# Expert weights of a mixture of experts in a ring of twelve slots, gate and up columns in one unit, and the last three experts combined on TensorE

**Profile.** One profiled execution on the slowest core, in us unless ns is written; L12 is line 12 of the kernel. 1 busy time (PEld: TensorE's weight loads), 2 busy tenths in 40 slices (PEclk: granted clock), 3 DMA queues, 4 the chain that ended last, 5 costly groups with the idle time before them and its releaser, 6 DMA issues.

```text
span 1827.3 us, 26693 instructions
## 1 busy us (share of the span) xinstructions
PE 1710.1 (94%) x10070; PEld 1128.5 (62%) x10070; DVE 554.1 (30%) x873; ACT 462.4 (25%) x651; POOL 131.1 (7%) x229
## 2 busy tenths in 40 slices
PE   6989998988999887879999999999999999999992
PEld 6989997957999787765444444444444444444441
DVE  5654444664444558232111111111111111111102
ACT  4344443543444354421111111111111111111110
POOL 3000000000000006100000000000000000000001
PEclk9989999978999989578999999999999999999996
DMA  9545552513555433106999999999999999999994
GB/s 358 184 145 187 187 183 98 189 66 104 186 185 189 167 106 126 47 23 243 423 422 422 422 422 422 423 423 422 422 422 422 422 422 423 422 422 422 422 421 163
DMA packets 78466, 528.92 MB, mean 289 GB/s; under 512 B 10720, under 2 KB 10837, under 8 KB 16341
## 3 DMA queue, kind: packets, MB, share of 16 engines
q1 hardware_dynamic: 71856, 517.19, 70.8%
q0 software_dynamic: 6512, 11.09, 1.8%
q10 hardware_dynamic: 52, 0.02, 0.0%
HBM read 520.26 MB, written 8.00 MB: 289 GB/s over the span
## 4 chain that ended last, share of the span: by engine, by line
PE 80%; DMA 9%; DVE 4%; ACT 2%; POOL 2%; issue 2%; SPq 0%; POOLq 0%; DVEq 0%; ACTq 0%
PE ps L1644 22%; PE ps L1653 11%; PE ps L226 11%; PE ps L227 10%; PE ps L228 10%; DMA raw<-in_moe_units 8%; PE ps L1663 6%; PE ps L1669 6%; ACT work L339 1%; DMA raw<-in_conv_units 1%; ACT w_hi L209 1%; PE ps L1355 1%; DVE h L408 1%; PE ps L1338 1%; POOL work L1303 0%
## 5 line engine op out<-in xcount | busy, mean ns | idle before, releaser
L1644 PE MATMUL ps<-raw,work 128*64 128x512 f32 x2048 | 490.1, 601 | 3.5 <-issue 0.8
L213 DVE TENSOR_TENSOR w_lo<-raw,w_hi 128x2048 fp32r<-128x2048 f32 (+2 forms) x110 | 246.8, 2245 | 240.0 <-ACT w_hi L209 239.5
L1644 PEld LDWEIGHTS ps<-raw,work 128*64 128x64 f32 x2048 | 130.6, 136 | 248.0 <-issue 158.3
L226 PE MATMUL ps<-xT_hi,w_hi 128*128 128x256 f32 x960 | 274.4, 286 | 4.5 <-DVE xT_lo L396 4.5
L227 PE MATMUL ps<-xT_lo,w_hi 128*128 128x256 f32 x960 | 273.8, 285 | 0.0
L228 PE MATMUL ps<-xT_hi,w_lo 128*128 128x256 f32 x960 | 273.6, 285 | 0.0
L209 ACT ACTIVATE w_hi<-raw 128x2048 fp32r<-128x2048 f32 (+2 forms) x110 | 206.4, 1876 | 238.3 <-PE ps L228 233.0
L1653 PE MATMUL ps<-raw,work 128*64 128x512 f32 x1024 | 234.3, 599 | 2.4 <-DMA raw<-in_moe_units 1.8
L226 PEld LDWEIGHTS ps<-xT_hi,w_hi 128*128 128x128 f32 x960 | 186.7, 194 | 5.9 <-issue 5.0
L1669 PEld LDWEIGHTS ps<-cst,work 128*128 128x128 f32 x1024 | 123.9, 191 | 103.8 <-issue 103.8
L227 PEld LDWEIGHTS ps<-xT_lo,w_hi 128*128 128x128 f32 x960 | 186.6, 194 | 0.8
(11 more groups left out here) (310 smaller groups left out, 1440.7 us busy)
## 6 DMA issues: line engine op xcount, KB each, us to landing
raw<-in_moe_units SPq DMA_DIRECT2D x384, 1024.0 KB, 12.4
raw<-in_ffn_units SPq DMA_DIRECT2D x66, 1024.0 KB, 4.7
raw<-in_conv_units SPq DMA_DIRECT2D x16, 1024.0 KB, 10.6
raw<-in_win_units SPq DMA_DIRECT2D x9, 1024.0 KB, 4.7
raw<-in_wo_units SPq DMA_DIRECT2D x4, 1024.0 KB, 4.7
raw<-in_wout_units SPq DMA_DIRECT2D x4, 1024.0 KB, 4.7
y_slots<-work POOLq DMA_DIRECT2D x124, 32.0 KB, 4.9
raw<-in_uq_units SPq DMA_DIRECT2D x4, 576.0 KB, 3.6
```

Of the source, the lines that this page charges most:

```text
L213: dve.tensor_tensor(w_lo[:, u % SPLIT, 0:n], raw[:, u % RAW, 0:n], w_hi[:, u % SPLIT, 0:n].bitcast(F32), ALU.subtract).then_inc(s("raw_rea ...
L226: pe.matmul(out_ap, stat_hi, mov_hi, start=first, stop=False, skip_group_check=True)
L1644: last = pe.matmul(ps[CAP * half:CAP * half + CAP, b, :], xstat[pair_buf][:, 4 * q + k, CAP * par:CAP * par + CAP], w[:, k, :], start=q == ...
```

**Starting point.**

| what | value |
|---|---|
| timed runs, median (lowest to highest) | 1826.57 us (1815.58 to 1826.85) |
| profiled execution, its own time | 1828.95 us |
| its span | 1827.3 us |
| PE busy, share of the span | 1710.1 us, 94% |
| DVE, ACT, POOL busy | 554.1, 462.4, 131.1 us |
| mean granted TensorE clock | 0.950 |
| expert weights | 384 transfers of 1024 KB, 12.4 us from issue to landing (median) |

**Computes.**

```python
NE, TOP_K, D_EXPERT, D_MODEL, SEQ = 64, 2, 512, 1024, 256
h = first_block(x, ...)        # short convolution, dense FFN, latent attention, dense FFN
h = h + mixer(rms_norm(h))     # gated linear attention and grouped-query attention

def hier_moe(x, w_group, b_group, w_expert, b_expert, w_gate, w_up, w_down):
    """Top-1 expert group, then top-2 experts within it; SwiGLU experts. x: (B,T,D)."""
    ...                        # gate, expert_id: two experts of one group for each token
    def run_block(args):
        xb, e = args
        h = jax.nn.silu(xb @ w_gate[e]) * (xb @ w_up[e])
        return h @ w_down[e]
    ys = lax.map(run_block, (xs, blk_expert)).reshape(P, D)
    y = jnp.zeros((N, D), x.dtype).at[slot_tok].add(ys * slot_gate[:, None])

out = rms_norm_2(h + hier_moe(rms_norm_2(h, norm2_gain), ...), final_gain)   # all float32
```

**Change tried.** The memory of `raw`, `w_hi` and `w_lo` becomes one ring of twelve slots for the expert weights; the dense layers still see the three old tensors in it. The first twelve units of the experts are asked for as soon as the slots' last readers in the dense layers are done. Every unit of gate and up now holds two input chunks of gate and of up: gate's sum goes to the lower half of a PSUM bank and up's to the upper half, so one copy by ScalarE and four transposes stand in the place of two copies and eight `fold` matmuls. The last three experts' outputs aren't stored: TensorE multiplies them by a one-hot matrix with the gates in it and adds them up in PSUM, and VectorE adds that to `h`. The four gathers wait for 61 experts' stores only, and VectorE adds their rows ahead of the last expert's product.

```diff
+RING = RAW + 2 * SPLIT
+RING_AT = 16512
...
-    raw = sb("raw", [P, RAW, UNIT])
-    w_hi = sb("w_hi", [P, SPLIT, UNIT], F32R)
-    w_lo = sb("w_lo", [P, SPLIT, UNIT], F32R)
+    ring = sb("ring", [P, RAW + 2 * SPLIT, UNIT])
+    raw = ring[:, 0:RAW, :]
+    w_hi = nc.alloc_sbuf_tensor_at("w_hi", [P, SPLIT, UNIT], F32R, offset=RING_AT + RAW * UNIT * 4)
+    w_lo = nc.alloc_sbuf_tensor_at("w_lo", [P, SPLIT, UNIT], F32R, offset=RING_AT + (RAW + SPLIT) * UNIT * 4)
+    assert nc.lookup_mloc(ring).addr == RING_AT
...
-    MU = U_MOE
-    STEP = U_MOE + 4
-    assert NE % 2 == 0 and RAW == 6
+    T_BANK, Y_BANK = 2, 3
+    assert NE % 4 == 0 and RING == 12
...
+    def slot_of(c):
+
+        k = c % RING
+        if k < RAW:
+            return (U_MOE + k) % RAW
+        return RAW + SPLIT * (k % 2) + (U_WOUT + 1 + (k - RAW) // 2) % SPLIT
+
+    def turn_of(at, c):
+
+        r, i = at
+        return r * (MOE_UNITS // RING) + i * 2 + (c // RING + 1)
+
...
     def moe_sp(sp):
+        def one(src, c, r, i):
+
+            if isinstance(r, int) and isinstance(i, int) and c < RING:
+                if c < RAW:
+                    sp.wait_ge(s("raw_read"), U_MOE + c - RAW + 1)
+                else:
+                    sp.wait_ge(s("used"), U_WOUT + 2 + (c - RAW) // 2)
+            else:
+                sp.wait_ge(s("moe_read"), r * MOE_UNITS + i * RING + (c - RING + 1))
+            sp.dma_start(ring[:, slot_of(c), :], src[0]).then_inc(s(f"moe_full{c % RING}"), 16)
+
+        def expert(e, c, r, i):
+            for q in range(6):
+                one(moe_unit(q, e if q < 4 else e - 1), c + q, r, i)
+
         def one_round(r):
             for q in range(4):
-                load(sp, MU + q, moe_unit(q, 0), r * NE)
-            with sp.Fori(0, NE - 1) as i:
-                for q in range(6):
-                    load(sp, MU + 4 + q, moe_unit(q, i + 1 if q < 4 else i), r * NE + i)
+                one(moe_unit(q, 0), q, r, 0)
+            for e in range(1, 3):
...
-        def unit(u, g):
-            pe.wait_ge(s(f"raw_full{u % RAW}"), g * 16 + 16 * (u // RAW + 1))
-            return raw[:, u % RAW, :]
-
-        def up_like(u, g, b, pair_buf, par, q):
-
-            w = unit(u, g).rearrange("p (k c) -> p k c", k=4)
-            for k in range(4):
-                half = k % 2
-                last = pe.matmul(ps[CAP * half:CAP * half + CAP, b, :], xstat[pair_buf][:, 4 * q + k, CAP * par:CAP * par + CAP], w[:, k, :],
-                                 start=q == 0 and k < 2, stop=q == 1 and k >= 2, skip_group_check=True)
-            last.then_inc(s("raw_read"), 1)
-
-        def down(u, g, b, q):
-
-            w = unit(u, g).rearrange("p (k c) -> p k c", k=2)
+        def unit(at, c):
+            pe.wait_ge(s(f"moe_full{c % RING}"), turn_of(at, c) * 16)
+            return ring[:, slot_of(c), :]
+
+        def up_like(at, c, b, pair_buf, par, q):
+
+            w = unit(at, c).rearrange("p (k s c) -> p k s c", k=2, s=2)
+            for k in range(2):
+                for half in range(2):
+                    last = pe.matmul(ps[CAP * half:CAP * half + CAP, b, :], xstat[pair_buf][:, 2 * q + k, CAP * par:CAP * par + CAP],
+                                     w[:, k, half, :], start=q == k == 0, stop=q == 3 and k == 1, skip_group_check=True)
+            last.then_inc(s("moe_read"), 1)
+
+        def down(at, c, q):
+
+            b = Y_BANK
+            w = unit(at, c).rearrange("p (k c) -> p k c", k=2)
             for k in range(2):
                 for half in range(2):
                     last = pe.matmul(ps[CAP * half:CAP * half + CAP, b, :], astat[:, 2 * q + k, :], w[:, k, 512 * half:512 * half + 512],
                                      start=q == k == 0, stop=q == k == 1, skip_group_check=True)
-            last.then_inc(s("raw_read"), 1)
+            last.then_inc(s("moe_read"), 1)
...
-        def fold(src, b, sem):
+        def turn(E):
+
+            pe.wait_ge(s("gu_read"), E + 1)
             for k in range(4):
-                last = pe.matmul(bank(b, CAP, CAP * k), wk(src + P * k, P), const("fold"), start=True, stop=True, skip_group_check=True)
-            last.then_inc(s(sem), 1)
-
-        def fold_g(E):
-            pe.wait_ge(s("g_read"), E + 1)
-            fold(GS, 4, "g_T")
-
-        def fold_u(E):
-            pe.wait_ge(s("u_read"), E + 1)
-            fold(US, 7, "u_T")
-
-        def step(e, E, g, pair, q, more):
+                last = pe.transpose(bank(T_BANK, P, P * k), wk(GU + P * k, P), ident)
+            last.then_inc(s("gu_T"), 1)
+
+        def turn_tail(r):
+
+            pe.wait_ge(s("tail_sel"), r + 1)
+            for i in range(TAIL):
+                for tt in range(TT):
+                    last = pe.transpose(bank(6 + i // 2, P, (i % 2) * T + P * tt), wk(SG_TAIL + 256 * i + P * tt, P), ident)
+            last.then_inc(s("tail_T"), 1)
+
+        def combine(r, i, G):
+
+            if i == 0:
+                pe.wait_ge(s("tail_st"), r + 1)
+            pe.wait_ge(s("y_out"), G + 1)
+            for tt in range(TT):
+                for half in range(2):
+                    rows = slice(CAP * half, CAP * half + CAP)
+                    last = pe.matmul(bank(4 + 2 * tt + half), work[rows, ST_AT[i] + P * tt:ST_AT[i] + P * tt + P],
+                                     work[rows, YS[(NP + i) % 2]:YS[(NP + i) % 2] + 512], start=i == 0, stop=i == TAIL - 1,
+                                     skip_group_check=True)
+                if i == TAIL - 1 or tt == 1:
+                    last.then_inc(s("combined"), 1)
+
+        def step(e, E, g, pair, q, gy, more, at):
             buf, par = q // 2 % 2, q % 2
+            c = 6 * q - 2
             if par == 0:
                 pe.wait_ge(s("xa"), pair + 1)
                 pe.wait_ge(s("xd"), pair + 1)
-            up_like(STEP, g, 0, buf, par, 0)
-            fold_u(g)
-            up_like(STEP + 1, g, 0, buf, par, 1)
-            up_like(STEP + 2, g, 1, buf, par, 0)
-            fold_g(E)
-            up_like(STEP + 3, g, 1, buf, par, 1)
+            up_like(at, c, par, buf, par, 0)
+            turn(g)
+            for k in range(1, 4):
+                up_like(at, c + k, par, buf, par, k)
             if more:
                 gather(pair + 1, par)
             pe.wait_ge(s("a_mul"), E)
             for half in range(2):
-                down(STEP + 4 + half, g, 5 + (1 - par), half)
+                down(at, c + 4 + half, half)
...
+            tail_step(step, r, NE - 3)
+            turn_tail(r)
+            tail_step(step, r, NE - 2)
+            combine(r, 0, g + (NE - 3))
+            g63, at, c = g + (NE - 1), (r, NE // 4 - 1), 16
+            up_like(at, c, 1, 1, 1, 0)
+            turn(g63 - 1)
+            for k in range(1, 4):
+                up_like(at, c + k, 1, 1, 1, k)
+            pe.wait_ge(s("a_mul"), g63)
+            down(at, c + 4, 0)
+            turn(g63)
+            down(at, c + 5, 1)
+            pe.wait_ge(s("a_mul"), g63 + 1)
+            down(at, c + 6, 0)
+            combine(r, 1, g63 - 1)
+            down(at, c + 7, 1)
+            combine(r, 2, g63)
...
-        def g_out(u, g):
-            act.wait_ge(s("raw_read"), num(u + 1, g))
-            act.activation(wk(GS, 512), bank(0), ACT.Copy).then_inc(s("g_read"), 1)
-
-        def silu(E, first=False):
-            act.wait_ge(s("g_T"), E + 1)
+            act.activation(xstat[buf][:, 0:4, :].rearrange("p k m -> p (k m)"), bank(4), ACT.Copy).then_inc(s("xa"), 1)
+
+        def gu_out(at, c, E, par, first=False):
+            act.wait_ge(s("moe_read"), units_before(at, c + 4))
             if not first:
-                act.wait_ge(s("a_mul"), E)
-            act.activation(wk(SI, 256), bank(4, 256), ACT.Silu).then_inc(s("si"), 1)
-
-        def y_out(u, g, par):
-
-            act.wait_ge(s("raw_read"), num(u + 1, g))
-            act.wait_ge(s("y_room"), g + 1)
-            act.activation(wk(YS[par], 512), bank(5 + par), ACT.Copy).then_inc(s("y_out"), 1)
-
...
-        def u_out(u, g):
-            dve.wait_ge(s("raw_read"), num(u + 1, g))
-            dve.tensor_copy(wk(US, 512), bank(1)).then_inc(s("u_read"), 1)
+            dve.tensor_copy(xstat[buf][:, 4:8, :].rearrange("p k m -> p (k m)"), bank(5)).then_inc(s("xd"), 1)
 
         def a_mul(E):
 
             dve.wait_ge(s("si"), E + 1)
-            dve.wait_ge(s("u_T"), E + 1)
-            dve.tensor_tensor(wk(AT, 256), bank(7, 256), wk(SI, 256), ALU.mult).then_inc(s("a_mul"), 1)
+            dve.tensor_tensor(astat, bank(T_BANK).rearrange("p (k s m) -> p k s m", k=4, s=2)[:, :, 1, :],
+                              wk(SI, 256).rearrange("p (k m) -> p k m", m=CAP), ALU.mult).then_inc(s("a_mul"), 1)
...
+        def add_combined(r):
+
+            for tt in range(TT):
+                dve.wait_ge(s("combined"), r * (TAIL + 1) + (TAIL + tt))
+                last = dve.tensor_tensor(h[:, tt, :], h[:, tt, :], ps[:, 4 + 2 * tt:6 + 2 * tt, :].rearrange("p b n -> p (b n)"), ALU.add)
```

(171 more changed lines are left out.)

32 lines of the change are left out of this document (18 added, 14 removed).

**After the run.** The edit saved 1.3% of the run time.

The changed kernel takes 1798.91 us (median of 4 runs, 1793.47 to 1805.41) against 1826.62 us (1815.58 to 1826.85): the ratio is 0.9871, with a 95% interval of 0.9822 to 0.9921, so about 24 us less. The difference of the medians, 27.7 us, flatters it: the times of either kernel lie in groups some 11 us apart (1793.7 and 1804.6 us after; 1815.6 and 1826.7 us before), and the median of after falls between its two.

A forecast was written before the change was run, and what follows sets the result against it. The prediction took the expert stage as bound by the weight stream at 422 GB/s, with TensorE close behind. It summed 1826.6 - 14.9 - 3 - 17 + 5 = 1797 us, range 1787 to 1809.

The forecast's parts named there:

- six more units: In the router, where the DMA engines are idle, six further weight units fit: 14.9 us less to stream.
- TensorE's saved work: Expert stage: two folds of 1.04 us become four transposes of 1.0 us; an expert takes 13.8 us, worth little by itself.
- the lead: Early experts: TensorE, now faster than the stream, uses up the weights loaded ahead within some fourteen experts.
- The stream fills sooner at the start: First experts: the weight stream, held back by slots there, fills sooner, worth about 3 us.
- The gathers run beside the stream and delay it: Late expert stage: the gathers, 2.1 MB, now run beside the weight stream and delay it by 5 us.
- The late gathers: Before VectorE's multiply for the last expert: gathers have about 28 us; one landing late could cost a few us.
- the end: 17 us less behind the stream: After the last weight unit: about 18 us follow instead of 35 us, so 17 us less.
- The way to a slower kernel: Expert stage: waiting TensorE does a seventh of its work at half clock, kernel about 1864 us; chance of slower 0.02.

**Why the prediction was right, and where its sum missed.**

The prediction was 1797 us and the median 1798.91 us, but the agreement is closer than the reasons deserve, and in part it is luck: the median of the changed kernel falls between two groups of run times. The prediction had 29.6 us to gain; the ratio of the runs says 24 us, and the profiles, from the first gate matmul to the end, 22.8 us (992.7 to 969.9 us). Up to the last weight byte its terms add up to 12.9 us (14.9 and 3 gained, 5 lost), and the stage became 13.1 us shorter (958.4 to 945.3 us). Nearly all of the missing 6.8 us is one thing behind that byte, which the prediction didn't see.

**The main cause: the stage of the experts lasts as long as its weight stream, which runs at 422 GB/s almost from its start to its end, and the change lets six more units pass before the stage begins.** The prediction took them at 14.9 us, by bytes over rate. With the ring cut back to six slots and everything else of the change kept, the stage from the first gate matmul to the last weight byte took 961.0 us instead of 945.3 us, 15.7 us more. This step was right.

**TensorE's saved work is worth little by itself.** The prediction said so, because the stream was already full at 422 GB/s and TensorE needed as long as the stream for an expert. The change takes 1.64 us an expert off TensorE (14.81 to 13.17 us). With all of that saved and only six slots, the stage, less the 4.2 us of gathers in it, was 1.6 us shorter than before. With 1.10 us of it put back into the changed kernel as extra transposes, 70 us in all, that kernel lost 3.2 us. But the twelve slots need some of it: the old TensorE was idle for only 5.0 us between the first gate matmul and the last weight byte, so with its old work it could have used about a third of the lead of 14.9 us. That is an estimate from the trace of the kernel before; a ring of twelve slots without the saved work wasn't run. One size was off: four transposes take 0.59 us, not 1.0 us, as they are four instructions where the same number of gather matmuls are eight. An expert takes 13.2 us of TensorE, not 13.8 us (the prediction's own terms give 13.7 us). So the lead is used up after some ten experts and not fourteen: TensorE's first waits for weights show between 960 and 980 us. As the stream sets the pace this moved nothing in the end.

**The stream fills sooner at the start.** Estimated at 3 us, without a working. With the ring of six slots the stage takes 961.0 us, of which 4.2 us are the gathers that now run in it; 956.8 us against 958.4 us before leaves 1.6 us. In the first 60 us after the first gate matmul the weights moved at 392 GB/s in the kernel with six slots and in the changed one, and at 373 GB/s before, which is worth 2.7 us. Right in kind, too high in size.

**The gathers run beside the stream and delay it.** Estimated at 5 us from 2.1 MB; with all outputs stored and the gathers behind the stream again, the stage took 941.1 us, 4.2 us less. A gather took 13.3 us from issue to landing beside the stream and 5.8 us alone. The Trainium skill ("DMA: Bandwidth & Descriptors", section "Queues, rings and completion order") says that a DMA engine takes turns between the queues it has work for; the trace agrees in so far as both streams go on and together stay at 415 to 420 GB/s from 1750 to 1770 us. The late gathers that the prediction feared cost nothing more in the changed kernel: VectorE had added the last of their rows at 1775.8 us, just as ScalarE began silu of the last expert, which VectorE needs for its next product.

**The step that failed is the end: 17 us less behind the stream.** The estimate was 18 us from the last weight unit to the end. The output does land 17.8 us after the last weight byte, but by two errors that cancel. Copy, combining matmuls, additions, norm and store took 12.8 us and not 16 us; and the prediction let the last down product begin at once, while it began 3.1 us after the last byte, as TensorE was still busy with the product before it and with the combining matmuls of the expert before. And the program ends only 24.6 us after the last byte, 9.7 us less than the 34.3 us of before (which the prediction had at 35 us) and not 17 us less: GpSimd's drain at the end of the program begins at 1790.8 us and takes 11.1 us, where before it took 1.0 us and was over well before the output had landed. In the kernel with one more drain right after the gathers had landed, that one took 10.5 us, unseen beside the last expert, the last one took 0.7 us, and 18.3 us followed the last weight byte instead of 24.6 us. So these 6.3 us are the drain's, and the prediction's sum had no term for how the engines leave the program.

**The way to a slower kernel didn't come.** It was that TensorE, waiting for weights, would lose its clock. From 1100 to 1300 us it was busy for 183 of 200 us and the granted clock stayed at 1.00, that is 2.4 GHz.

In sum, from the first gate matmul on: 15.5 us for the twelve slots, 3.2 us for two thirds of TensorE's saved work, 5.2 us for the combining net of gathers and drain, each measured by taking it out of the changed kernel; together 23.9 us, against 22.8 us that the profiles differ by. The parts lean on each other (the lead is of use only to a TensorE that can catch up), so their sum need not be exact, and the 3.2 us are no measure of what the saved work as a whole does for the ring.

One thing stays open: what leaves GpSimd with 11 us to drain. It comes with the combining on TensorE and the earlier gathers: with all outputs stored and the gathers last, the drain took 1.0 us. It isn't the time since its last transfer, since one more small transfer 13 us ahead of the drain left it at 11.1 us.

**What to carry to other kernels.**

Where the DMA engines are full for a whole stage, look for the idle stretch ahead of it: each megabyte that can be brought in there takes its full stream time off the end, as long as the engines can work faster than the stream and so catch up. Engine work taken away in such a stage gained 1.6 us by itself here; its use is to make that catching up possible. Freed memory of an earlier stage is the place to put it. When the tail is cut short, work that used to hide behind it comes into sight, so look at the queues' rows of the last line of the program, and not only at the chain of waits, which ends with the last computing instruction.

**What the runs showed of the hardware that was not expected.**

- GpSimd's drain took 1.0 us in the two kernels whose gathers came last and ran alone, and 10.5 to 11.1 us in the five whose gathers ran beside the weight stream (in one of them as the added drain). Whether the stream beside the gathers is the cause isn't shown. The cost falls due once: after a drain of 10.5 us the next took 0.7 us.
- A float32 transpose of 128x128 is one MATMUL record; four took 0.59 us and fourteen 1.68 us, so one more costs 0.11 us. A float32 matmul of the same output size, as in the gather, is two records, and eight such matmuls took 1.98 us, 0.25 us each.
- With one core at work, reads from HBM kept 421 to 423 GB/s in every slice of 45 us from 900 to 1757 us, with stores of 32 KB and TensorE at 91 to 100% beside them.
